# Two MoE layers: tables and first gathers ahead of the shared expert's last tile, block 0 in other weight buffers, gathers of 128 rows

### Which function is being tuned?

```python
def moe_ffn(x, router_w, router_bias, w_gate, w_up, w_down, sw_gate, sw_up, sw_down):
    scores = sigmoid(xt @ router_w)
    _, idx = top_k(scores + router_bias, 8)
    gate = take(scores, idx); gate = gate / sum(gate) * 2.5
    # the 4096 (token, expert) pairs are sorted by expert; each expert's are cut into blocks of 128 rows
    def expert_block(tok, e):
        xb = xt[tok]
        h = silu(xb @ w_gate[e]) * (xb @ w_up[e])
        return h @ w_down[e]
    routed = segment_sum(expert_block(...) * row_gate, row_tok)
    shared = (silu(xt @ sw_gate) * (xt @ sw_up)) @ sw_down
    return routed + shared
```

### What does the change do?

Four things are changed in each MoE layer. In the diff below the parts stand in the order SyncE, GpSimd, ScalarE, VectorE, TensorE; `shared_hidden(n)`, `shared_gate_up(n)`, `shared_down(m)` and `add_shared(m)` hold the bodies of the loops that were there, and the same exchange of slots (3 - 3 * s for 3 * s) is made wherever W is read. (1) TensorE builds the tables before the shared expert's gate/up tile 3, not behind it; GpSimd issues gathers 0 and 1 before that tile's product; SyncE stores and reloads the table of the overflow blocks' experts earlier. (2) Even blocks use the weight slots 3 to 5 and odd ones 0 to 2, and the second layer's projection weights are placed so that slots 3 to 5 come free first there too. (3) ScalarE and VectorE split block 0's weights ahead of the last shared tiles' copies and additions, and rows of block 1 are transposed and split behind block 0's gate/up product. (4) A gather names all 128 rows of a block, those without a token being out of bounds and skipped; before, it named 48, 64, 80, 96 or 128 rows, chosen by four register reads and branches. Scatters are unchanged.

```diff
-        WL = (WL0, WL1)
+        WL = (WL1, WL0)
...
-            slot = (i if i < n_first else i - n_first) % SLOTS
-            if key == ("sd", 1):
-                slot = 2
+            slot = (i if i < n_first else i - n_first + 2) % SLOTS
...
                         if freed[slot][0] is used:
                             sp.wait_ge(*freed[slot])
-                            load(slot, slot // 3)
+                            load(slot, 1 - slot // 3)
                     if used is s_mix[l]:
                         store_acc(0)
                         store_acc(1)
+                        sp.wait_ge(s_tab, 2 * l + 2)
+                        sp.dma_start(etab[l].rearrange("(a b) -> a b", b=1), etmp[:, 1:2]).then_inc(s_et, 16)
+                        sp.wait_ge(s_et, 16 * (l + 1))
+                        sp.dma_start(erow[:, E:NB], etab[l:l + 1, :]).then_inc(s_er, 16)
                 store_acc(2)
                 store_acc(3)
-                sp.wait_ge(s_tab, 2 * l + 2)
-                sp.dma_start(etab[l].rearrange("(a b) -> a b", b=1), etmp[:, 1:2]).then_inc(s_et, 16)
-                sp.wait_ge(s_et, 16 * (l + 1))
-                sp.dma_start(erow[:, E:NB], etab[l:l + 1, :]).then_inc(s_er, 16)
                 sp.wait_ge(s_er, 16 * (l + 1))
...
-                        load(3 * s + c, e)
+                        load(3 - 3 * s + c, e)
...
-                    load(3 * s + 2, e)
+                    load(5 - 3 * s, e)
...
-                for n in range(NT):
+                for n in range(NT - 1):
+                    shared_hidden(n)
                     if n in (1, 2):
                         mix_in(l, n - 1)
                 pool.wait_ge(s_tab, 2 * l + 2)
...
                 def gather(b, s):
 
-                    slots = some_slots(b)
                     pool.tensor_copy(IDXG[:, s:s + 1], IDX[:, bass.ds(b, 1)]).then_inc(s_ic[l], 1)
                     pool.wait_ge(s_ic[l], b + 1 if isinstance(b, int) and b < 3 else b * 2 - 2)
                     pool.sem_inc(s_go, 1)
-
-                    def rows(r):
-                        pool.indirect_dma_start(XG[0:r, s, :], None, xrows,
-                                                bass.IndirectOffsetOnAxis(IDXG[0:r, s:s + 1], axis=0),
-                                                bounds_check=T - 1, oob_is_err=False).then_inc(s_ga[l][s], 16)
-
-                    by_size(slots, rows)
+                    pool.indirect_dma_start(XG[:, s, :], None, xrows, bass.IndirectOffsetOnAxis(IDXG[:, s:s + 1], axis=0),
+                                            bounds_check=T - 1, oob_is_err=False).then_inc(s_ga[l][s], 16)
...
                 gather(0, 0)
                 gather(1, 1)
+                shared_hidden(NT - 1)
                 pool.wait_ge(s_tx[l], 1)
                 gather(2, 0)
...
+                shared_gate_up(0)
+                shared_gate_up(1)
+                shared_down(0)
+                shared_gate_up(2)
+                shared_down(1)
+                act.wait_ge(s_tab, 2 * l + 2)
+                n = act.value_load(extra[0:1, 0:1], min_val=0, max_val=OVER // 2) + E // 2
+                weights_high(0, 0, 0)
+                shared_gate_up(3)
+                shared_down(2)
+                shared_down(3)
+                act.wait_ge(s_ax[1], 2 * l + 2)
+                act.wait_ge(s_xr[l], 16 * NT)
-                for s in range(2):
-                    rows_high(s, s)
-                    weights_high(s, s, 0)
+                rows_high(0, 0)
+                weights_high(1, 1, 0)
                 silu(0, 0)
+                rows_high(1, 1)
                 step(0, 0, 0, True)
...
-                        act.wait_ge(s_mw[l][3 * s + c], it * 16 + 16)
-                        A(WH[:, s, c, :], W[:, 3 * s + c, :], ACT.Copy).then_inc(s_wh[l], 1)
+                        act.wait_ge(s_mw[l][3 - 3 * s + c], it * 16 + 16)
+                        A(WH[:, s, c, :], W[:, 3 - 3 * s + c, :], ACT.Copy).then_inc(s_wh[l], 1)
...
-                for m in (2, 3):
-                    dve.wait_ge(s_sye[l], 2 * m + 2)
-                    dve.wait_ge(s_acc[l][m % 2], 16)
-                    v.scalar_tensor_tensor(AXB[:, m % 2, :], X[:, m, :], ALPHA, YS[:, m % 2, :],
-                                           ALU.mult, ALU.add).then_inc(s_ax[1], 1)
...
-                for s in range(2):
-                    rows_low(s, s)
-                    weights_low(s, s)
+                dve.wait_ge(s_sgu[l], NT)
+                weights_low(0, 0)
+                add_shared(2)
+                add_shared(3)
+                dve.wait_ge(s_ax[1], 2 * l + 2)
+                dve.wait_ge(s_xr[l], 16 * NT)
+                rows_low(0, 0)
+                weights_low(1, 1)
                 hidden(0, 0)
+                rows_low(1, 1)
                 step(0, 0, True)
...
                 sh_down(0)
                 sh_gate_up(2)
                 sh_down(1)
-                sh_gate_up(3)
 
                 for n in range(NT):
                     pe.wait_ge(s_pj[l], n + 1)
                     for j in range(8):
                         last = mm(PS[:, 0, 256:256 + 2 * NB], PJ[:, n % 2, j, :], RR[:, n % 2, j, :],
                                   start=(n == 0 and j == 0), stop=(n == NT - 1 and j == 7))
                     last.then_inc(s_tb[l], 1)
+                sh_gate_up(3)
                 sh_down(2)
                 sh_down(3)
...
                 rows_T(0, 0, 0)
+                gate_up(0, 0)
                 rows_T(1, 1, 0)
-                gate_up(0, 0)
                 step(0, 0, 0, True)
```

More of the change, by code:

```diff
@@ L531, in moe, with shared_hidden @@
                 link(pool.memset(XG[:, 0:2, :], 0.0))
-                for n in range(NT):
+                def shared_hidden(n):
                     pool.wait_ge(s_ssl[l], 2 * n + 2)
@@ L657, in moe @@
                 A(SC, PS[:, 0, 0:256].rearrange("p (n e) -> p n e", n=NT), ACT.Sigmoid).then_inc(s_sc, 1)
[L658 to L681, removed]
+                def shared_gate_up(n):
+                    act.wait_ge(s_sgu[l], n + 1)
+                    if n >= 2:
+                        act.wait_ge(s_sh[l], n - 1)
+                    A(SLs[:, n % 2, :], PS[:, 4 + n % 2, 0:F], ACT.Silu).then_inc(s_ssl[l], 1)
+                    A(UPs[:, n % 2, :], PS[:, 4 + n % 2, F:2 * F], ACT.Copy).then_inc(s_ssl[l], 1)
@@ new lines, in shared_down @@
+                def shared_down(m):
+                    act.wait_ge(s_sht[l], m + 1)
+                    if m >= 2:
+                        act.wait_ge(s_sy[l], 2 * (m - 1))
+                    A(HTs[:, m % 2, :], PS[:, 6, 0:F], ACT.Copy).then_inc(s_she[l], 1)
+                    for h in range(2):
+                        act.wait_ge(s_sy[l], 2 * m + h + 1)
+                        if m >= 2 and h == 0:
+                            act.wait_ge(s_ax[0], 2 * l + m - 1)
+                        A(YS[:, m % 2, h * 512:(h + 1) * 512], PS[:, 7 if h == 0 else 3, :], ACT.Copy).then_inc(s_sye[l], 1)
@@ L975, in moe, with add_shared @@
                 dve.wait_ge(s_tab, 2 * l + 2)
-                for m in (2, 3):
+                n = dve.value_load(extra[0:1, 0:1], min_val=0, max_val=OVER // 2) + E // 2
+                def add_shared(m):
                     dve.wait_ge(s_sye[l], 2 * m + 2)
@@ L980, in moe @@
                                            ALU.mult, ALU.add).then_inc(s_ax[1], 1)
-                n = dve.value_load(extra[0:1, 0:1], min_val=0, max_val=OVER // 2) + E // 2
-                dve.wait_ge(s_ax[1], 2 * l + 2)
-                dve.wait_ge(s_xr[l], 16 * NT)
                 def rows_low(b, s):
@@ L994, in weights_low @@
                         dve.wait_ge(s_wh[l], b * 2 + 1 + c)
-                        v.tensor_tensor(WL[s][:, c, :], W[:, 3 * s + c, :], WH[:, s, c, :].bitcast(F32),
+                        v.tensor_tensor(WL[s][:, c, :], W[:, 3 - 3 * s + c, :], WH[:, s, c, :].bitcast(F32),
                                         ALU.subtract).then_inc(s_wl[l], 1)
@@ L1359, in down_proj @@
                     pe.wait_ge(s_he[l], b + 1)
-                    pe.wait_ge(s_mw[l][3 * s + 2], it * 16 + 16)
+                    pe.wait_ge(s_mw[l][5 - 3 * s], it * 16 + 16)
                     if not (isinstance(b, int) and b == 0):
@@ L1363, in down_proj @@
                         pe.wait_ge(s_yv[l], b)
-                    wd = W[:, 3 * s + 2, :].rearrange("p (k n) -> p k n", k=2)
+                    wd = W[:, 5 - 3 * s, :].rearrange("p (k n) -> p k n", k=2)
                     for h in range(2):
```

### Where does the old version spend its time?

The page is one execution under the profiler, slowest core; times in us unless marked ns, Lnnn a source line. Parts: engine busy times, 40 slices in busy tenths (PEclk is TensorE's granted clock), DMA queues, the critical chain, the costliest instruction groups (busy, mean ns, idle before and its releaser), DMA issues.

```text
span 2638.1 us, 35588 instructions
## 1 busy us (share of the span) xinstructions
PE 2329.4 (88%) x9437; PEld 1630.2 (62%) x9437; DVE 1693.9 (64%) x1753; ACT 1063.3 (40%) x1199; POOL 773.3 (29%) x682
## 2 busy tenths in 40 slices
PE   8652997999999999959999999798999999998995
PEld 4220455666666666638988888454666666666663
DVE  5997455666667676653267887536666666666665
ACT  2334014555555555422234333212545555544552
POOL 3663023434434444310000000002334343443432
PEclk9875998999999999979999999899999999999998
DMA  6110138999999999933322222232999999999994
GB/s 203 44 52 0 40 120 269 346 345 344 334 342 354 347 357 341 311 115 111 90 80 71 82 78 67 82 112 90 352 329 349 332 343 319 349 350 304 352 333 147
DMA packets 189297, 592.57 MB, mean 225 GB/s; under 512 B 18781, under 2 KB 88453, under 8 KB 153908
## 3 DMA queue, kind: packets, MB, share of 16 engines
q1 hardware_dynamic: 165140, 517.92, 54.9%
q0 software_dynamic: 24096, 73.88, 11.9%
HBM read 547.11 MB, written 51.38 MB: 227 GB/s over the span
## 4 chain that ended last, share of the span: by engine, by line
DMA 34%; PE 32%; DVE 12%; POOLq 10%; issue 9%; POOL 2%; ACT 1%; SPq 0%; DVEq 0%; ACTq 0%
DMA acc<-BIG,IDXS 30%; PE PS L1455 10%; POOLq L546 8%; DVE BIG L1084 6%; PE PS L1439 5%; PE PS L1237 4%; DMA BIG<-xrows,IDXG 3%; PE PS L1271 2%; PE PS L1367 2%; PE PS L1346 2%; POOL IDXG L572 1%; PE PS L1468 1%; PE PS L1493 1%; POOL IDXS L586 1%; PE PS L1333 1%
## 5 line engine op out<-in xcount | busy, mean ns | idle before, releaser
L995 DVE TENSOR_TENSOR WL<-W,WH 128x2048 fp32r<-128x2048 f32 x276 | 620.4, 2289 | 190.4 <-ACT WH L691 190.4
L1367 PE MATMUL PS<-W,BIG 128*128 128x512 f32 x1104 | 513.1, 609 | 2.0 <-DVE BIG L1007 2.0
L691 ACT ACTIVATE WH<-W 128x2048 fp32r<-128x2048 f32 x276 | 512.3, 1907 | 5.2 <-DMA W<-in_exp_w_up 2.8
L1346 PE MATMUL PS<-WH,XH 128*128 128x512 f32 x1104 | 444.8, 403 | 0.7 <-DVE XL L988 0.7
L595 POOL DMA_INDIRECT acc<-BIG,IDXS x138 | 335.3, 2429 | 355.8 <-issue 319.6
L1346 PE MATMUL PS<-WH,XL 128*128 128x512 f32 x1104 | 433.0, 392 | 0.0
L1346 PE MATMUL PS<-WL,XH 128*128 128x512 f32 x1104 | 431.3, 391 | 0.0
L1367 PEld LDWEIGHTS PS<-W,BIG 128*128 128x128 f32 x1104 | 206.2, 197 | 210.5 <-issue 207.9
L988 DVE TENSOR_TENSOR XL<-PS,XH 128x1024 fp32r<-128x1024 f32 x138 | 169.0, 1225 | 142.0 <-ACT XH L685 142.0
L1333 PE MATMUL PS<-ident,BIG 128*128 128x128 f32 x1104 | 156.7, 286 | 95.8 <-DMA BIG<-xrows,IDXG 93.8
L1346 PEld LDWEIGHTS PS<-WH,XL 128*128 128x128 f32 x1104 | 208.1, 188 | 45.0
(11 more groups left out here) (233 smaller groups left out, 3106.1 us busy)
## 6 DMA issues: line engine op xcount, KB each, us to landing
W<-in_exp_w_gate SPq DMA_DIRECT2D x138, 1024.0 KB, 6.6
W<-in_exp_w_up SPq DMA_DIRECT2D x138, 1024.0 KB, 8.8
W<-in_exp_w_down SPq DMA_DIRECT2D x138, 1024.0 KB, 7.8
RAW<-in_w_kv SPq DMA_DIRECT2D x48, 512.0 KB, 3.8
RAW<-in_attn_w_q SPq DMA_DIRECT2D x24, 512.0 KB, 3.7
W<-in_conv_w_in SPq DMA_DIRECT2D x8, 1024.0 KB, 11.4
acc<-BIG SPq DMA_DIRECT2D x9, 512.0 KB, 3.7
W<-in_conv_w_out SPq DMA_DIRECT2D x4, 1024.0 KB, 6.5
```

The costliest lines, as they stand in the source:

```text
L691: A(WH[:, s, c, :], W[:, 3 * s + c, :], ACT.Copy).then_inc(s_wh[l], 1)
L995: v.tensor_tensor(WL[s][:, c, :], W[:, 3 * s + c, :], WH[:, s, c, :].bitcast(F32), ALU.subtract).then_inc(s_wl[l], 1)
L1346: last = mm(PS[:, 3 + s, :].rearrange("p (a b) -> p a b", a=2), a, w, start=(k == 0 and i == 0), stop=(k == KT - 1 and i == 2))
L1367: last = mm(PS[:, 5 + h, :], HTm[:, s, k * P:(k + 1) * P], wd[:, k, h * 512:(h + 1) * 512], start=(k == 0), stop=(k == 1))
```

### How long did it take before?

| | before |
|---|---|
| time, median of 3 runs | 2628.21 us (2623.14 to 2629.42) |
| the profiled execution's own time | 2639.86 us |
| its span in the profile | 2638.1 us |
| TensorE busy | 2329.4 us (88%) |
| VectorE busy | 1693.9 us (64%) |
| ScalarE busy | 1063.3 us (40%) |
| GpSimd busy | 773.3 us (29%) |
| mean granted clock | 0.946 |
| DMA | 592.57 MB, mean 225 GB/s |

### Did it help?

Faster: a run takes 1.1% less time than it did.

The changed kernel takes 2599.7 us (median of 6 runs, 2588.83 to 2609.01) against 2628.82 us before (6 runs, 2621.37 to 2634.64). The ratio is 0.989, with a 95% interval from 0.9859 to 0.9921: 29 us, or 1.1%, faster. The profiled execution took 2604.84 us and spans 2603.1 us, against 2639.86 and 2638.1 us. Every ratio here uses the fast runs of a kernel alone; of the four runs of the kernel with nothing but the new gathers one, 2619.09 us, is slow and left out, and its trace is of that run.

What follows compares the result with a forecast made beforehand. The prediction took TensorE to bound the expert loops, its idle time being almost all for gathered rows, with DMA engines also full. It summed 8 + 30 - 20 = 18 us faster: 2611 us, range 2578 to 2662 us.

Steps and rivals of the forecast that it cites:

- The starts, 8 us gained: Start of each layer's expert loop: earlier gathers, later block 1 transposes and early weight splits gain 4 us a layer, 8 in all.
- The loop's ceiling, 34 us a layer: Expert loop: TensorE is busy 619.54 of 654.00 us, so little beyond 34 us a layer can be gained.
- Gathers start some 3 us sooner after each scatter, worth 30 us: Expert loop: without GpSimd's register reads and branches gathers start about 3 us earlier, making about 30 us of TensorE's idle reachable.
- Skipped rows, 20 us lost: Gathers of 128 rows: nearly 8,000 more small packets at a guessed 50 ns on one of 16 engines; 20 us counted lost.

### Why was the prediction right in its total and wrong in its parts?

The forecast was 2611 us, 18 us faster, made of 8 us from the loop starts, 30 us from gathers issued earlier, and 20 us lost to skipped rows. Measured were 2599.7 us, 29 us faster, inside its range of 2578 to 2662 us. (2628.21 less 18 is 2610, not 2611.) That the total came near was in part luck, since two misses offset each other: in the two traces the starts lost 9 us where 8 us gained were forecast, and the loops gained 44 us where 10 us were. The main cause of the gain is that GpSimd no longer reads four registers and branches ahead of each gather: with the gathers changed and nothing else the kernel took 0.986 of the time before (interval 0.980 to 0.992, 37 us), with everything but the gathers changed 1.003 (interval 0.9998 to 1.0057).

**The starts, 8 us gained: this step failed.** Forecast were 4 us in each layer, from gathers issued before the last shared tile, block 1 transposed behind block 0's product, and block 0's weights split early. The traces show 1.3 us lost in the first layer and 7.7 us in the second. Block 0's gate/up product started 3.4 us sooner in this pair of traces (413.57 us, not 417.00 us), but the other kernels don't bear that out: with reads and branches it began at 414 to 417 us in the old order and at 418 us in the new one. What wasn't priced is what came behind it: with block 1's transposes moved there, their copies by ScalarE and VectorE left TensorE waiting 2.4 us, and the granted clock in the two products was 0.67 and 0.79, where it had been 0.75 and 1.00. The two products took 15.7 us instead of 12.8 us. From the first product to block 0's down product all eight kernels in the old order took 14.8 to 15.6 us, the two in the new order 16.9 to 19.8 us. What happened once in each layer's first microseconds was judged by when it begins, not by when the next step can end.

**The loop's ceiling, 34 us a layer: not reached by the change, but too low.** It was TensorE's idle time, 654.00 less 619.54 us. The loops gained 19.4 and 24.6 us. But with the new gathers and with VectorE's subtraction taking its second input from PSUM, so that GpSimd is held up by nothing, the first loop came down from 721.0 to 668.7 us, 52 us less. TensorE's idle time in the whole loop had been 37.4 us; its busy time for the same blocks fell as well, from 683.59 to 667.34 us, at a mean granted clock of 1.00 instead of 0.99. The loop then takes 9.98 us for each of the 67 steps between its 68 blocks; TensorE was busy 563.92 of the 564.00 us from 436 to 1000 us, so this is its own time for a block.

**Gathers start some 3 us sooner after each scatter, worth 30 us: the gain is there, its mechanism only half right.** The mean from a scatter's issue to the next gather's went from 5.09 to 3.88 us, 1.2 us, not 3, because much of the register reads' time had been under the making of the scatter's descriptors: four reads of 2.8 us ahead of the gather lengthen that distance by 1.4 us (5.16 against 3.73 us). Nor did the rows land sooner after the scatter: the median from a gather's issue to its landing rose from 7.3 to 9.3 us, for a reason that no run settles. Where such reads stand decides their price: with four unused reads ahead of each gather and no branches the kernel took 0.996 of the time before; with the same reads behind the gather, where they delay the scatter, 1.040, although its gathers followed the scatters after 3.21 us, sooner than in the changed kernel. What counts is GpSimd's way through a whole block against TensorE's 10.0 us; with the reads behind the gather it became 11.5 us, and its reads, copies and waits filled the chain.

**What the prediction didn't see: GpSimd is held up by VectorE.** A scatter issued while VectorE subtracts one SBUF tensor from another took 2.70 us to make its descriptors, otherwise 1.46 us, and the more of the subtraction was still to come, the longer: 3.56 us when it had just begun, 1.46 us near its end. Before, 102 of 120 scatters in the loops began beside that subtraction, after the change 56 of 126, and the median from issue to landing of a scatter went from 9.0 to 8.0 us; scatters go one after the other, and their transfers made up 30% of the chain before and 20% after. With the second input of that subtraction in PSUM instead of SBUF (the low part of the weights is then not computed), its own length unchanged, a scatter took 1.46 us on the mean, and the first loop of the kernel before took 674.8 us instead of 721.0 us. On that footing the new gathers were worth 0.8% of the whole (6.1 us in the first loop, 15.3 us in the second), where alone on the real one they were worth 1.4%, with an interval of 0.8% to 2.0%. That the difference comes through fewer scatters being held up fits the counts, but it is within the noise and not shown. The Trainium skill, GPSIMD Engine Reference, section "1. Specifications", says that GpSimd's SBUF interfaces are shared with VectorE, with contention for VectorE instructions that have two SBUF inputs; the traces agree, with 1.46 against 2.70 us for a scatter.

**Skipped rows, 20 us lost: the count was right, the price depends on the rest.** Nearly 8,000 more small packets were forecast, and 7,824 came. Their 50 ns were a guess. With register reads and branches kept, naming all 128 rows cost 2.0%, 52 us, 0.38 us a block, where 20 us were assumed. Without reads and branches no such price shows: in the order of before, naming 96 rows took 0.987 of the time before, against 0.986 for 128, and at 0.38 us for 57 rows the 32 rows a block would have made 29 us. The size was off by more than two where the step could be seen, and the step did not show where it counted.

**What stays open.** The branches ahead of a gather cost 2.4% (1.020 of the time before with them, 0.996 without, both with the reads and 128 rows), though the mean from a scatter to the next gather was nearly the same, 5.03 and 5.16 us; from there to the next scatter it was 6.25 and 5.81 us. In the traces 103 of 119 scatters began beside VectorE's subtraction with the branches and 61 of 122 without, so the branches may act by where they put the scatter in VectorE's cycle. That is argued, not shown.

### What carries over to other kernels?

An engine at 30% busy can still be on the chain: count its register reads, branches and waits for one round of the loop, and compare with the round of the engine that bounds it. A register read is cheap while its engine is making descriptors and dear right behind. And when an untouched instruction changes its length between two traces, look at what the other engines do at the moment it begins. A loop's length in one trace is one sample: compare several before giving a gain to a loop. At a loop's start, follow the chain two products deep before counting a gain.

### What the hardware did that wasn't expected

- A gather's row that is out of bounds still leaves a packet: 7,824 more packets (24,096 to 31,920) moved 0.03 MB more. The counter of reads from DRAM rose by 32.05 MB, 4,096 bytes for each, though the software queue's share of the engines' time stayed at 12%.
- VectorE's subtraction with two SBUF inputs lengthened a scatter that GpSimd began while it ran from 1.46 to 2.70 us and a gather from 1.06 to 2.22 us, left one that was already running alone, and kept its own length of 2.29 us. The first loop lost 46 us by it, 0.7 us a block.
- Four register reads on GpSimd took 2.8 us, and moving them from ahead of the gather to behind it cost 4.4%. The Trainium skill, DMA: Bandwidth & Descriptors, section "Latency and other measured facts", gives about 600 ns as the floor of one such load. The trace differs, and it decides: GpSimd's 1,104 loads of this kind before took 287 ns at the least and 471 ns by the median, and a read comes to 0.7 us only with the register operations around it.
